# Sample attention: loads of cached values issued from ScalarE's queue, loads of cached keys from SyncE's

**Trace summary.** How to read it: one execution, slowest core, us unless ns; L and a number is a source line. 1 busy time by engine, 2 the same in 40 slices (tenths; PEclk the granted TensorE clock), 3 DMA queues, 4 the chain that set the end, 5 groups by cost and what they waited for, 6 DMA issues and landing times. The chain is left out here.

```text
span 1948.7 us, 22386 instructions
## 1 busy us (share of the span) xinstructions
PE 1705.4 (88%) x8256; PEld 1379.8 (71%) x8256; DVE 846.9 (43%) x1589; ACT 540.9 (28%) x784; POOL 567.6 (29%) x273
## 2 busy tenths in 40 slices
PE   6599999969999588876689689999999999999984
PEld 1488888857777476655568568887878787878863
DVE  3931222025555345564656313333333333333489
ACT  0322222225555145541225321111111111111121
POOL 0333323244000025584100132222222222222355
PEclk9699999989999688986789899999999999999997
DMA  7534443361210567764053211111111111111122
GB/s 269 190 135 149 174 152 130 109 196 42 60 32 0 161 191 216 223 205 145 2 171 105 76 44 44 44 43 43 43 43 43 43 43 43 43 43 43 43 86 92
DMA packets 136429, 192.95 MB, mean 99 GB/s; under 512 B 9643, under 2 KB 84443, under 8 KB 136228
## 3 DMA queue, kind: packets, MB, share of 16 engines
q1 hardware_dynamic: 124246, 169.68, 27.6%
q10 hardware_dynamic: 12128, 22.55, 3.1%
HBM read 163.20 MB, written 29.00 MB: 99 GB/s over the span
## 5 line engine op out<-in xcount | busy, mean ns | idle before, releaser
L2237 POOL TENSOR_TENSOR mlp_w_lo<-w_room,mlp_w_hi 128x2048 fp32r<-128x2048 f32 x31 | 143.5, 4631 | 320.5 <-ACT mlp_w_hi L2233 320.4
L2538 PE MATMUL ps<-mix_hi,mlp_w_hi 128*128 128x512 f32 x512 | 205.5, 401 | 15.2 <-DVE mlp_w_lo L2237 9.7
L2436 DVE TENSOR_TENSOR x<-x,ps 128x512 f32<-128x512 f32 x224 | 153.9, 687 | 142.3 <-PE ps L2609 141.5
L2415 DVE TENSOR_TENSOR mlp_h_lo<-mlp_pos,mlp_h_hi 128x512 fp32r<-128x512 f32 x64 | 69.4, 1084 | 333.0 <-ACT mlp_h_hi L2339 331.0
L2538 PE MATMUL ps<-mix_lo,mlp_w_hi 128*128 128x512 f32 x512 | 203.7, 398 | 0.0
L2538 PE MATMUL ps<-mix_hi,mlp_w_lo 128*128 128x512 f32 x512 | 203.6, 398 | 0.0
L2609 PE MATMUL ps<-mlp_w_hi,mlp_h_hi 128*128 128x512 f32 x448 | 175.9, 393 | 5.6 <-PE ps L2544 4.7
L2609 PE MATMUL ps<-mlp_w_hi,mlp_h_lo 128*128 128x512 f32 x448 | 174.5, 389 | 0.0
L2609 PE MATMUL ps<-mlp_w_lo,mlp_h_hi 128*128 128x512 f32 x448 | 174.3, 389 | 0.0
L603 POOL TENSOR_TENSOR inp_a_lo<-inp_room,inp_a_hi 128x2048 fp32r<-128x2048 f32 x24 | 110.5, 4605 | 215.8 <-ACT inp_a_hi L649 215.8
L628 PE MATMUL ps<-inp_whi,z_hi 128*128 128x512 f32 x384 | 151.3, 394 | 10.6 <-DVE inp_wlo L575 7.8
(11 more groups left out here) (361 smaller groups left out, 3444.7 us busy)
## 6 DMA issues: line engine op xcount, KB each, us to landing
w_room<-in_w_ff SPq DMA_DIRECT2D x32, 1024.0 KB, 7.0
inp_room<-in_w_ada SPq DMA_DIRECT2D x16, 1024.0 KB
proj<-inp_row ACTq DMA_DIRECT2D x54, 256.0 KB, 2.4
x<-in_cache_k SPq DMA_DIRECT2D x48, 256.0 KB, 5.3
cache_V<-in_cache_v SPq DMA_DIRECT2D x48, 256.0 KB, 4.5
mod_w<-in_w_ada SPq DMA_DIRECT2D x4, 2048.0 KB, 15.8
x<-in_x_prompt SPq DMA_DIRECT2D x16, 512.0 KB, 9.7
inp_room<-in_w_ada_f SPq DMA_DIRECT2D x8, 1024.0 KB
```

The lines of the kernel that those rows point to most:

```text
L2237: pool.tensor_tensor(lo, raw, hi.bitcast(F32), ALU.subtract).then_inc(ready, 1)
L2415: dve.tensor_tensor(h_lo[s][:, j, cols], pos[u % 2][:], h_hi[s][:, j, cols].bitcast(F32), ALU.subtract).then_inc(h_ready, 1)
L2436: dve.tensor_tensor(dst, dst, ps[:, 5 + o % 3, :], ALU.add).then_inc(added, 1)
L2538: mm = pe.matmul(ps[:, u, :], w[:, k, j * P:(j + 1) * P], z[:, k, rows], start=(k == 0 and a == 0), stop=(k == KT - 1 and a == 2))
```

**Timings so far.**

| | us |
|---|---|
| median of 3 runs | 1948.59 (1942.55 to 1955.06) |
| profiled execution | 1950.54 |
| its span | 1948.7 |
| TensorE busy | 1705.4 (88%) |
| VectorE busy | 846.9 (43%) |
| ScalarE busy | 540.9 (28%) |
| GpSimd busy | 567.6 (29%) |

**Task.**

```python
def _dilated_branch_sample(q, k_all, v_all, L, window, dil):
    T = q.shape[1]
    n = window // dil
    idx = L + jnp.arange(T)[:, None] - dil * jnp.arange(n + 1)[None, :]
    valid = idx >= 0
    idxc = jnp.maximum(idx, 0)
    kg = k_all[:, idxc]
    vg = v_all[:, idxc]
    s = jnp.einsum('bqhd,bqkhd->bhqk', q, kg).astype(F32) * (HEAD_DIM ** -0.5)
    p, lse = _masked_softmax(s, valid[None, None])
    o = jnp.einsum('bhqk,bqkhd->bqhd', p, vg.astype(F32))
    return o, lse.transpose(0, 2, 1)
```

**Change tried.** The function that loads a value chunk moves out of SyncE's program and is called from ScalarE's, between its copies; the first sequence's values are still loaded by SyncE. SyncE then has the key loads alone. The wait for `v_ready` ahead of each load moves with it.

```diff
+        def load_values(eng, q, c):
+            if q:
+                eng.wait_ge(v_ready, 3 * (q - 1) + c + 1)
+            load_cached(eng, io, "cache_v", V, v_in, q, c)
+            if c == 2:
+                eng.dma_start(v_new[q % 2][:], v_put[:, q:q + 1, :]).then_inc(vn_in[q % 2], 16)
+
         @block.sync
...
             for c in range(3):
-                values(0, c)
+                load_values(sp, 0, c)
             for i in range(PAIRS):
-                j = i - 1
-                keys(2 * i + 1, 0)
-                if i:
-                    values(2 * j + 1, 1)
-                keys(2 * i + 1, 1)
-                if i:
-                    values(2 * j + 1, 2)
-                keys(2 * i + 1, 2)
-                if i:
-                    values(2 * i, 0)
-                keys(2 * i + 2, 0)
-                if i:
-                    values(2 * i, 1)
-                keys(2 * i + 2, 1)
-                if i:
-                    values(2 * i, 2)
-                keys(2 * i + 2, 2)
-                values(2 * i + 1, 0)
-            for c in (1, 2):
-                values(DB - 1, c)
+                for b in range(2):
+                    for c in range(3):
+                        keys(2 * i + 1 + b, c)
...
                 keys(i, 2)
                 if i:
+                    load_values(act, 2 * j + 1, 0)
                     values(2 * j, 1)
                 keys(i, 3)
                 if i:
+                    load_values(act, 2 * j + 1, 1)
                     values(2 * j, 2)
                 keys(i, 4)
                 keys(i, 5)
                 if i:
+                    load_values(act, 2 * j + 1, 2)
                     values(2 * j + 1, 0)
                 keys(i, 6)
                 keys(i, 7)
                 if i:
+                    load_values(act, 2 * i, 0)
                     values(2 * j + 1, 1)
                     take_rows(j, 0)
                 keys(i, 8)
                 if i:
+                    load_values(act, 2 * i, 1)
                     values(2 * j + 1, 2)
                 keys(i, 9)
+                if i:
+                    load_values(act, 2 * i, 2)
                 values(2 * i, 0)
                 exponent(i)
...
             probs(j, 1)
+            load_values(act, DB - 1, 0)
             values(2 * j, 1)
             values(2 * j, 2)
             for c in range(3):
+                if c < 2:
+                    load_values(act, DB - 1, c + 1)
                 values(2 * j + 1, c)
```

**Forecast.** TensorE's waiting on PSUM copies by ScalarE, then VectorE, more than bandwidth, was taken to set the pace. 31.5 us for three pairs plus about 3 us in the tail, less 4.7 us of key waits, gave +30: 1979 us, range 1957 to 2003.

**Outcome.** The kernel now needs 2.6% more time.

The change costs 50 us: 1998.93 us (median of 4 runs, 1989.92 to 2005.16) against 1949.03 us (4 runs) of the kernel before, a ratio of 1.0255 with a 95% interval of 1.0222 to 1.0288.

What follows compares the result with a forecast made beforehand.

Steps and rivals of the forecast that it cites:

- TensorE waits on ScalarE's key copies, and that sets the pace: Key transposes: ScalarE, then VectorE, must copy each group out of PSUM before TensorE gets the buffer back; no size given.
- There are only 4.7 us to win from earlier key loads: Key loads stood behind value loads in SyncE's queue, but TensorE itself waited only 4.7 us for keys.
- The value copy slips behind four issues, the wait ends at copy + 4.6 us, three issues and the next value copies follow, and the key copy is 5.5 us late: Third group's pair, ScalarE's order: key copy begins near 780.9 instead of 775.39, 5.5 us later.
- About 5 us more in the second half, 10.5 us per pair, 31.5 us in three: Second half of each pair repeats copy, key group, load: about 5 us more; 3 x 10.5 = 31.5 us.
- The tail's issues cost about 3 us: Tail of the stage: load issues in ScalarE's order add about 3 us.
- Nothing takes it back later: After the delays: GpSimd's residuals and the work behind them shift too, so nothing recovers the loss; no size given.
- The other way, 1942 us: ScalarE's idle slots swallow the issues and the waits: ScalarE: key loads on time, 4.7 us and some queue delay return; about 1942 us; chances 0.04 faster, 0.22 within 1%.

**Why the prediction was right, and where its sum was short.**

The forecast was 1979 us, 1957 to 2003, slower by over 1%. Measured was 1998.9 us: the way and the range were right, the size (+30 against +50) was not.

**The main cause.** The load calls of the cached values put two things ahead of ScalarE's key copies: a wait until GpSimd has taken the residual of the piece just copied (4.6 us), and then the issuing. Each pushes the next value copy, and so the next residual and the next wait. In the three pairs of sequences that have them this costs 44.1 us (142.2 to 186.3 us, from the first to the last of the softmax's exponentials, of which each pair has one). The waits put in alone, with all loads left on SyncE, cost 11.9 us there (kernel 1963.4 us); the issues alone, with GpSimd's work cut to 32 of 512 columns in both kernels, cost 2.4 us there (whole kernel 1945.4 against 1940.0 us). Together that is 14.3 us, so by difference about 30 of the 44 us arise only where both stand in one order. With the same calls from the same queue at places where ScalarE had been idle and GpSimd was done, the kernel took 1949.2 us, ratio 1.0001 (0.9977 to 1.0025): neither the queue nor the number of issues is the cause.

**Point by point.**

- *TensorE waits on ScalarE's key copies, and that sets the pace.* Right: after the change TensorE waits 41.3 us (20.9 + 20.4) for VectorE's part of a key group, which follows ScalarE's copy; before it waited 5.9 us.
- *There are only 4.7 us to win from earlier key loads.* Right: TensorE's waits after the change show none for keys, and with the calls at the idle places the three pairs took 138.8 us, 3.4 us less than before.
- *The value copy slips behind four issues, the wait ends at copy + 4.6 us, three issues and the next value copies follow, and the key copy is 5.5 us late.* Right: counted from the first key copy of its pair, that key copy started at 18.35 us before (775.39 - 757.04) and at 23.23 us after (789.29 - 766.06), 4.9 us later. In the other two pairs it is 4.4 and 7.5 us.
- *About 5 us more in the second half, 10.5 us per pair, 31.5 us in three.* The step that failed: this term measured 44.1 us; the pairs became 12.8, 15.2 and 16.1 us longer (the exponentials between the first and the last began at 753.15 and 802.52 us before, at 760.69 and 825.28 us after). In ScalarE's timeline, the first and the last key copy of the third pair, before the change:

```profile
757.04 1.01 ACT L1695 CAST mix_hi<-ps 128x1024 fp32r<-128x1024 f32 x1 [1.01 <-PE ps L1580]
...
795.28 1.01 ACT L1695 CAST mix_hi<-ps 128x1024 fp32r<-128x1024 f32 x1
```

  and after it:

```profile
766.06 1.01 ACT L1678 CAST mix_hi<-ps 128x1024 fp32r<-128x1024 f32 x1 [1.01 <-PE ps L1563]
...
815.56 1.00 ACT L1678 CAST mix_hi<-ps 128x1024 fp32r<-128x1024 f32 x1
```

  Up to this last key copy the sum nearly held: it is 11.3 us late here, 10.3 and 13.6 us in the other two pairs, 35.2 us in all against 31.5 (the second halves cost 5.9, 6.4 and 6.1 us instead of 5). The sum ended there, and the pair did not. Behind that copy each of the three pairs lost another 2.5 us up to the next exponential, 7.4 us that the prediction put at nothing. Two things make them, in every pair. A VectorE subtraction of 32 columns took 2.62 us in place of 1.43 to 1.45, while GpSimd worked. In the third pair, before:

```profile
796.32 1.43 DVE L1816 TENSOR_TENSOR mix_lo<-kT_new,mix_hi 128x32 fp32r<-128x32 f32 x1 [1.06 <-ACT mix_hi L1695]
```

  and after:

```profile
816.59 2.62 DVE L1809 TENSOR_TENSOR mix_lo<-kT_new,mix_hi 128x32 fp32r<-128x32 f32 x1 [3.87 <-ACT mix_hi L1678]
```

  And the twelve score matmuls that follow ran at half the clock: 2.8 us in place of 1.5, counted from the first one's start to that of the matmul behind them. In these windows the columns are the window, its length, the busy us of TensorE, its weight loads, VectorE, ScalarE and GpSimd (instructions), the granted clock as a share of full speed, the DMA share and GB/s; the twelve matmuls before the change:

```profile
799.00:800.60 1.60, 1.56 (x13) 1.56 (x14) 0.00 (x0) 0.00 (x0) 1.60 (x1) 1.00 1.08 320
```

  and after it, with the first of them in the timeline:

```profile
820.40:823.40 3.00, 2.90 (x13) 2.90 (x14) 0.05 (x1) 1.58 (x1) 1.34 (x1) 0.50 0.53 173
```

```profile
820.50 0.59 PE L1576 MATMUL ps<-mix_hi,cache_q_hi 128*128 128x264 f32 x1 [6.53 <-DVE mix_lo L1812]
```

  The granted clock of 0.50 is the lower of the two levels, 1.2 GHz; TensorE had stood idle for 6.5 us before it. Another 1.5 us passed between the third pair's opening exponential and its first key copy: TensorE was still at the values of the pair before, and eight of these matmuls ran at the lower clock too (granted 0.50 from 757 to 761 us), 3.35 us in place of 1.85. Over the three pairs the granted clock was 0.89, 0.90 and 0.96 before and 0.80, 0.81 and 0.81 after, and TensorE was busy for 128.9 us in place of 116.6 with about the same instructions. Of these 12 us the score matmuls (1.3 us per pair) and the eight value matmuls (1.5 us) put about 5.3 on the path; whether the rest lies on it was not measured.
- *The tail's issues cost about 3 us.* Right: 3.2 us (34.1 to 37.3 us, behind the last exponential), and 3.5 us in the kernel where only the calls in the three pairs were moved.
- *Nothing takes it back later.* Right: 47.3 of the 49.5 us between the two spans lie in the three pairs and the tail.
- *The other way, 1942 us: ScalarE's idle slots swallow the issues and the waits.* Not at these places. With the calls moved to idle slots the cost was gone, but 1949.2 us is no gain either.

The Trainium skill, page "DMA: Bandwidth & Descriptors", section "Issuing engines are not separate DMA queues", says that issuing from several engines saves only the time it takes to initiate the transfers. For the whole kernel the runs are in line with it: with the calls well placed it took what it took before (1949.2 against 1948.4 us). How much of the 3.4 us that the three pairs gained there was issuing time was not measured.

**What to carry to other kernels.**

Before a load moves to a compute engine's queue, look at what it waits for and not at how long it takes to issue: if it waits for another engine to be done with what this engine has just produced, the engine's program order turns a pipeline into a series. Place such a call at least one consumer's latency behind the producing instruction, in a slot where the engine was idle anyway; here that alone was worth 50 us. And carry the sum to the end of the period: a late producer also leaves TensorE idle, and here the matmuls behind 6.5 us of idle time ran at 1.2 GHz, half the clock that they had before.

**What the runs showed of the hardware.**

VectorE's subtraction of 32 columns with both inputs in SBUF took longer beside GpSimd's subtractions. Its rows (count, busy us, mean ns, idle before), 690 to 930 us, before:

```profile
L1816 DVE TENSOR_TENSOR mix_lo<-kT_new,mix_hi 128x32 fp32r<-128x32 f32 x7 | 10.5, 1501 | 18.1 <-ACT mix_hi L1695 18.1
```

after:

```profile
L1809 DVE TENSOR_TENSOR mix_lo<-kT_new,mix_hi 128x32 fp32r<-128x32 f32 x7 | 15.9, 2277 | 35.4 <-ACT mix_hi L1678 35.4
```

and after, with GpSimd's residuals cut to 32 columns:

```profile
L1812 DVE TENSOR_TENSOR mix_lo<-kT_new,mix_hi 128x32 fp32r<-128x32 f32 x7 | 2.0, 282 | 11.5 <-ACT mix_hi L1679 11.5
```

An operation of 0.28 us took five to eight times that on average, and in the third pair it ended just as GpSimd's subtraction ended, after the change (819.21 and 819.16 us) as before it (797.75 and 797.69). The subtraction of 1024 columns that reads PSUM and SBUF took 1.22 us in both kernels, also where GpSimd's ran beside it (at 808.74 us after the change). The Trainium skill, page "SBUF — State Buffer", section "Who interferes with whom", says that a VectorE instruction with two SBUF inputs contends with a GpSimd instruction that reads SBUF; the trace agrees.

ScalarE's queue issued while the copy ahead of it still ran: the copy and the first of four issues both start at 776.60 us. Four issues (2.54 us) behind a copy of 1.01 us thus held ScalarE up for 1.63 us only.
